# Odd attention interleaved with its gate projections, and modulation blocks respread, in a two-block transformer kernel

**Profile.** One profiled execution on the slowest core, in us unless ns is written; L12 is line 12 of the kernel. 1 busy time (PEld: TensorE's weight loads), 2 busy tenths in 40 slices (PEclk: granted clock), 3 DMA queues, 4 the chain that ended last, 5 costly groups with the idle time before them and its releaser, 6 DMA issues. The chain is left out here.

```text
span 1515.0 us, 23045 instructions
## 1 busy us (share of the span) xinstructions
PE 1454.8 (96%) x9543; PEld 1236.2 (82%) x9554; DVE 770.1 (51%) x1281; ACT 616.6 (41%) x1131; POOL 290.6 (19%) x217
## 2 busy tenths in 40 slices
PE   7999999889999989999999999999999999999997
PEld 6978899477755668888888887888998779899997
DVE  6685434455379454223322234864544876455453
ACT  4445543354268443221122223442443564343342
POOL 2003463041000021111012111444500131021121
PEclk9999999799999999999999999999999999999999
DMA  8614555865100133223222233232450344556441
GB/s 235 212 46 166 205 196 205 319 252 221 69 0 1 56 138 141 103 77 141 83 84 94 96 110 116 84 111 83 143 192 28 132 149 177 212 178 226 167 164 46
DMA packets 36127, 206.87 MB, mean 137 GB/s; under 512 B 4968, under 2 KB 9496, under 8 KB 14904
## 3 DMA queue, kind: packets, MB, share of 16 engines
q1 hardware_dynamic: 32832, 199.58, 36.3%
q10 hardware_dynamic: 2376, 3.04, 1.0%
q0 software_dynamic: 816, 2.78, 0.6%
HBM read 202.76 MB, written 2.62 MB: 136 GB/s over the span
## 5 line engine op out<-in xcount | busy, mean ns | idle before, releaser
L639 DVE TENSOR_TENSOR w_split<-ring,w_split 128x1024 fp32r<-128x1024 f32 (+1 forms) x140 | 187.8, 1344 | 363.4 <-ACT w_split L634 363.3
L634 ACT ACTIVATE w_split<-ring 128x1024 fp32r<-128x1024 f32 (+1 forms) x140 | 157.7, 1132 | 391.0 <-PE lin L2019 342.4
L2017 PE MATMUL lin<-hn_hi,w_split 128*128 128x512 f32 (+1 forms) x768 | 265.7, 346 | 0.0
L2019 PE MATMUL lin<-hn_hi,w_split 128*128 128x512 f32 (+1 forms) x768 | 264.1, 344 | 0.0
L2018 PE MATMUL lin<-hn_lo,w_split 128*128 128x512 f32 (+1 forms) x728 | 248.5, 341 | 0.0
L2017 PEld LDWEIGHTS lin<-hn_hi,w_split 128*128 128x128 f32 x768 | 145.6, 190 | 18.3 <-issue 1.3
L2019 PEld LDWEIGHTS lin<-hn_hi,w_split 128*128 128x128 f32 x768 | 145.6, 190 | 17.4
L2018 PEld LDWEIGHTS lin<-hn_lo,w_split 128*128 128x128 f32 x728 | 138.1, 190 | 15.8 <-issue 0.5
L2018 PE MATMUL lin<-hid_split,w_split 128*128 128x512 f32 (+1 forms) x348 | 121.4, 349 | 0.0
L584 POOL TENSOR_TENSOR hn<-hn 128x256 f32<-128x256 f32 (+1 forms) x36 | 43.7, 1213 | 332.7 <-ACT hn L731 332.3
L598 POOL CAST hid_split<-arena 128x512 fp32r<-128x512 f32 (+1 forms) x44 | 25.1, 570 | 421.9 <-DVE arena L1136 421.9
(11 more groups left out here) (496 smaller groups left out, 3119.7 us busy)
## 6 DMA issues: line engine op xcount, KB each, us to landing
ring<-ada_in SPq DMA_DIRECT2D x48, 1024.0 KB, 5.0
ring<-ssm_in_in SPq DMA_DIRECT2D x24, 1024.0 KB, 4.8
ring<-od_in_in SPq DMA_DIRECT2D x12, 1024.0 KB, 5.5
ring<-ffn0a_in_in SPq DMA_DIRECT2D x11, 1024.0 KB, 4.9
ring<-ffn0b_in_in SPq DMA_DIRECT2D x11, 1024.0 KB, 4.8
ring<-ffn1a_in_in SPq DMA_DIRECT2D x11, 1024.0 KB, 7.5
ring<-ffn1b_in_in SPq DMA_DIRECT2D x11, 1024.0 KB, 5.0
ring<-ev_in_in SPq DMA_DIRECT2D x9, 1024.0 KB, 13.2
```

Source lines behind the costliest of these rows:

```text
L634: act.activation(parts[:, 0], w, ACT.Copy).then_inc(sig("w_high"), 1)
L639: dve.tensor_tensor(parts[:, 1], w, parts[:, 0].bitcast(F32), ALU.subtract).then_inc(sig("w_low"), 1)
L2017: mm(lin[0:m, tile % RING, 0:width], hi, x_hi, start=kt == 0, stop=False)
L2019: ins = mm(lin[0:m, tile % RING, 0:width], lo, x_hi, start=False, stop=kt == kts - 1)
```

**Timings so far.**

| what | value |
|---|---|
| time, median of 3 runs | 1516.27 us (1510.02 to 1516.72) |
| profiled execution: time, span | 1516.81 us, 1515.0 us |
| TensorE busy | 1454.8 us (96% of the span) |
| VectorE, ScalarE, GpSimd busy | 51%, 41%, 19% |
| DMA | 206.87 MB, mean 137 GB/s |
| mean granted TensorE clock | 0.98 of full speed |
| odd input units 2 to 23, TensorE | about 185 to 255 us |
| odd attention up to its output projection | about 255 to 320 us |

**Task.**

```python
def odd_layer(hn, rel_bias, w_in, w_out, q_g, k_g):
    q, k, v, gate, qi, ki, wi = split_cols(hn @ w_in, ODD_SPLITS)   # 1024, 256, 256, 1024, 512, 64, 8
    q = rms_norm(q.reshape(bsz, L, C_HEADS, C_HEAD_DIM), q_g)       # 8 heads of 128, 2 key heads
    k = rms_norm(k.reshape(bsz, L, C_KV_HEADS, C_HEAD_DIM), k_g)
    ...
    att = dsa_attention(q, k, v, qi, ki, wi, rel_bias)
    return (att * jax.nn.silu(gate)) @ w_out

def dsa_attention(q, k, v, qi, ki, wi, rel_bias):                  # per block of 128 queries
    rel = relu(einsum('bqhd,bsd->bqhs', qi_blk, ki) * IDX_DIM ** -0.5)
    score = einsum('bqhs,bqh->bqs', rel, w_blk)                     # causal mask
    _, idx = lax.top_k(score, topk)                                 # 64 keys of each query
    ...
    p = softmax(q k^T * Dh ** -0.5 + bias, on the chosen keys)
    return einsum('bqhgk,bqkhd->bqhgd', p, v_sel)

# second block, for each of two layers and for each of two condition vectors:
mod = silu(c) @ ada_w[i] + ada_b[i]                                 # 1024 x 6144, needs no activation of the first block
```

**Modification.** The input units and the attention of the odd layer become one loop over units 2 to 23. Behind the units stand, one by one: an `ada` block, the index products (units 4 to 9, before at every second unit), the value transposes, the head sums of squares one head at a time, the head norm rows (17), the scores (18, 19) and the first three transposes of the probabilities (22). The first six gate tiles leave PSUM by Copy in place of Silu, and one Silu works on them together later. Four modulation blocks move into the even layer, two behind `s5_in` and two ahead of its scores, with their loads ahead of the last two blocks of `ev_in`. The weight stream of the odd layer alternates one `od_in` with two `ada`, then one with one. At both feed-forward layers two `ada` blocks go ahead of the first two input blocks in the stream, where all four stood behind them; TensorE's order there is unchanged. The number of modulation blocks and of all other products is unchanged.

```diff
@@ -56,15 +56,18 @@
 
 
 STREAM = [
-    ("ev_in", 9, 2 * KT * P), ("glu", 2, 4 * 4 * P), ("ev_out", 4, 2 * KT * P), ("od_in", 1, 2 * KT * P),
-    ("ada", 3, 2 * KT * P), ("od_small", 1, KT * SMALL), ("od_in", 1, 2 * KT * P), ("ada", 1, 2 * KT * P),
-    ("od_in", 10, 2 * KT * P), ("ada", 20, 2 * KT * P), ("od_out", 4, 2 * KT * P),
+    ("ev_in", 7, 2 * KT * P), ("ada", 4, 2 * KT * P), ("ev_in", 2, 2 * KT * P), ("glu", 2, 4 * 4 * P),
+    ("ev_out", 4, 2 * KT * P), ("od_in", 1, 2 * KT * P), ("ada", 3, 2 * KT * P), ("od_small", 1, KT * SMALL),
+    ("od_in", 2, 2 * KT * P), ("ada", 1, 2 * KT * P),
+    *[(name, n, 2 * KT * P) for _ in range(6) for name, n in (("od_in", 1), ("ada", 2))],
+    *[(name, 1, 2 * KT * P) for _ in range(3) for name in ("od_in", "ada")], ("ada", 1, 2 * KT * P),
+    ("od_out", 4, 2 * KT * P),
     ("qkv", 2, 2 * KT * P), ("ada", 4, 2 * KT * P), ("qkv", 4, 2 * KT * P), ("w_o", 4, 2 * KT * P),
-    ("ffn0a_in", 2, 2 * KT * P), ("ada", 4, 2 * KT * P), ("ffn0a_in", FH - 2, 2 * KT * P),
+    ("ada", 2, 2 * KT * P), ("ffn0a_in", 2, 2 * KT * P), ("ada", 2, 2 * KT * P), ("ffn0a_in", FH - 2, 2 * KT * P),
     ("ffn0a_out", KT, FH * P), ("ffn0b_in", FH, 2 * KT * P), ("ffn0b_out", KT, FH * P),
     ("ssm_dt", 1, KT * 2 * M_HEADS), ("ssm_in", 1, 2 * KT * P), ("ada", 2, 2 * KT * P), ("ssm_in", 23, 2 * KT * P),
     ("ada", 10, 2 * KT * P), ("ssm_out", 8, DT_ * P),
-    ("ffn1a_in", 2, 2 * KT * P), ("ada", 4, 2 * KT * P), ("ffn1a_in", FH - 2, 2 * KT * P),
+    ("ada", 2, 2 * KT * P), ("ffn1a_in", 2, 2 * KT * P), ("ada", 2, 2 * KT * P), ("ffn1a_in", FH - 2, 2 * KT * P),
     ("ffn1a_out", KT, FH * P), ("ffn1b_in", FH, 2 * KT * P), ("ffn1b_out", KT, FH * P),
 ]
 SLOT = 2 * KT * P
@@ -90,7 +93,7 @@
 AUX_TILES = [
     ("bias", 1), ("norm0", 2), ("s5_bt", 8), ("qk_norm0", 1), ("s5_bu", 4), ("s5_k", 4), ("over_qk_norm0", 3), ("v_tok0", 1),
     ("scores0", 6), ("s5_y", 2), ("probs0", 8), ("out0", 4),
-    ("norm1", 2), ("wi", 1), ("index", 6), ("kq_norm1", 1), ("over_kq_norm1", 5), ("v_tok1", 1), ("scores1", 6), ("probs1", 8),
+    ("norm1", 2), ("wi", 1), ("index", 6), ("v_tok1", 1), ("kq_norm1", 1), ("over_kq_norm1", 5), ("scores1", 6), ("probs1", 8),
     ("out1", 8),
     ("norm2", 2), ("rope_k", 1), ("v_tok2", 2), ("rope", 2), ("norm3", 2),
     ("norm4", 2), ("ssm_rows", 1), ("bc_tok", 4), ("bx_tok", 4), ("xc_tok0", 2), ("xc_tok1", 2), ("states0", 2),
@@ -1577,6 +1580,7 @@
             copies(act, "s5_k", 4, lambda ps: ps.rearrange("p (a b) -> p a b", a=2),
                    lambda n: kmat[:, 2 * n:2 * n + 2, :])
             copies(act, "v_tok0", 1, lambda ps: ps[:, 0:L], lambda n: v_tok.rearrange("p a b -> p (a b)"))
+            ada_copies(act, 0, 1)
             ev_tiles(10, 12)
             softmax_exps(act, own, 0, (lg0, lg1), small, True)
             ev_tiles(12, 14)
@@ -1631,6 +1635,22 @@
                 if kt == 5:
                     weights_hi(act, "od_in", 2)
             weights_hi(act, "od_in", 3)
+            def row_exps(qt):
+
+                act.wait_ge(sig("maxima1"), qt + 1)
+                logits = (lh0, lh1)[qt]
+                for h in range(OD_HEADS):
+                    ins = act.activation(logits[:, h, :], logits[:, h, :], ACT.Exp, bias=small[:, 2 + qt, h:h + 1],
+                                         accum_out=small[:, 6 + qt, h:h + 1])
+                ins.then_inc(sig("exps1"), 1)
+
+            def turned_probs(heads):
+
+                for h in heads:
+                    tile = aux_of["probs1"] + h
+                    full(act, "aux", tile)
+                    frees(act.activation(pt1[:, h, :], aux[:, tile % AUX, 0:3 * P], ACT.Copy), "aux", tile)
+
             into = [ki] + [qi[:, n] for n in range(4)] + [k1[:, n] for n in range(2)] + \
                 [v1[:, n] for n in range(2)] + [q1[:, n] for n in range(8)] + [gate1[:, n] for n in range(8)]
             for n, dst in enumerate(into):
@@ -1643,34 +1663,41 @@
                     act.activation(ki[64:P], lin[0:64, tile % RING, 0:L], ACT.Copy)
                     frees(act.activation(wi_rows, lin[64:SMALL, tile % RING, 0:L], ACT.Copy), "lin", tile)
                 else:
-                    frees(act.activation(dst, lin[:, tile % RING, 0:L], ACT.Silu if n >= 17 else ACT.Copy), "lin", tile)
-                if n == 4:
-                    ada_copies(act, 0, 1)
-                if n >= 6 and n % 2 == 0 and (n - 6) // 2 < 6:
-
-                    m = (n - 6) // 2
+                    frees(act.activation(dst, lin[:, tile % RING, 0:L], ACT.Silu if n >= 23 else ACT.Copy), "lin", tile)
+                if n == 17:
+                    roots(act, "kq_norm1", 20, 1.0 / P)
+                if n == 20:
+                    row_exps(0)
+                if n == 21:
+                    row_exps(1)
+                if n == 22:
+                    for m in range(RING):
+                        taken(act, "lin", lin_of["od_in"] + 21 - m)
+                    act.activation(gate1[:, 0:6], gate1[:, 0:6], ACT.Silu)
+                    turned_probs(range(3))
+                    weights_hi(act, "od_out", 0)
+                if n == 23:
+                    weights_hi(act, "od_out", 1)
+                if 5 <= n < 11:
+                    m = n - 5
                     tile = aux_of["index"] + m
                     full(act, "aux", tile)
                     if m >= 2:
                         act.wait_ge(sig("rel_used"), m - 1)
                     frees(act.activation(rel[:, m % 2], aux[:, tile % AUX], ACT.Relu, scale=64 ** -0.5), "aux", tile)
-            taken(act, "lin", lin_of["od_in"] + 23)
-            own.mark(act.activation(sq1[:, 0:2, :], k1, ACT.Square))
-            act.activation(sq1[:, 2:10, :], q1, ACT.Square).then_inc(sig("squares_qk1"), 1)
-            ada_copies(act, 1, 1)
-            roots(act, "kq_norm1", 20, 1.0 / P)
-            copies(act, "v_tok1", 1, lambda ps: ps, lambda n: v_tok1.rearrange("p a b -> p (a b)"))
-            ada_copies(act, 2, 2)
-            softmax_exps(act, own, 1, (lh0, lh1), small, False)
-            ada_copies(act, 4, 1)
-            copies(act, "probs1", OD_HEADS, lambda ps: ps[:, 0:3 * P], lambda h: pt1[:, h, :])
-            ada_copies(act, 5, 1)
-            weights_hi(act, "od_out", 0)
-            weights_hi(act, "od_out", 1)
+                if n in (5, 6) or 9 <= n < 17:
+                    m = n - 5 if n < 9 else n - 7
+                    taken(act, "lin", lin_of["od_ki"] + n)
+                    act.activation(sq1[:, m, :], dst, ACT.Square).then_inc(sig("squares_qk1"), 1)
+                if n == 10:
+                    copies(act, "v_tok1", 1, lambda ps: ps, lambda n: v_tok1.rearrange("p a b -> p (a b)"))
+                if n in (4, 8, 12, 16, 23):
+                    ada_copies(act, {4: 1, 8: 2, 12: 3, 16: 4, 23: 5}[n], 1)
+            turned_probs(range(3, OD_HEADS))
             for n in range(OD_HEADS):
                 taken(act, "aux", aux_of["out1"] + n)
                 act.activation(q1_hi[:, n, :], q1[:, n, :], ACT.Copy).then_inc(sig("q1_high"), 1)
-                if n % 4 == 3:
+                if n in (1, 5):
                     weights_hi(act, "od_out", 2 + n // 4)
             second_block_scalar(act, own)
 
@@ -1932,8 +1959,9 @@
                 tile = aux_of["out1"] + n
                 full(dve, "aux", tile)
                 frees(tt(q1[:, n, :], aux[:, tile % AUX, 0:L], gate1[:, n, :], ALU.mult), "aux", tile)
-                if n:
-                    q1_low(n - 1)
+                if n > 1:
+                    q1_low(n - 2)
+            q1_low(KT - 2)
             q1_low(KT - 1)
             modulations(dve, own, 0, 6)
 
@@ -2091,10 +2119,10 @@
                                      start=kt == terms[0], stop=kt == terms[-1])
                 fills(ins, "aux")
 
-            def head_rows(name, groups, parts):
+            def head_rows(name, groups, parts, first=0, end=None):
 
                 pe.wait_ge(sig("roots_wide" if parts == 2 else name), 1)
-                for n in range(groups):
+                for n in range(first, groups if end is None else end):
                     tile = aux_of["over_" + name] + n // 2
                     if n % 2 == 0:
                         begin("aux", tile)
@@ -2137,7 +2165,7 @@
             def ev_unit(m):
 
                 n, j = divmod(m, 2)
-                b = block_of["ev_in"] + n
+                b = blocks_of["ev_in"][n]
                 if j == 0:
                     pe.wait_ge(w_in[b % RING], 16 * (b // RING + 1))
                 tile = lin_of["ev_in"] + m
@@ -2204,6 +2232,7 @@
             s5_in(0)
             ev_unit(13)
             s5_in(1)
+            ada(2)
             def tokens(name, src, n_src):
                 tile = aux_of[name]
                 begin("aux", tile)
@@ -2231,8 +2260,8 @@
                 fills(ins, "aux")
 
 
-            def scores(layer, q, k):
-                for n in range(6):
+            def scores(layer, q, k, tiles=range(6)):
```

(86 more changed lines are left out.)

**Predicted.** TensorE, busy for 96% of the span, was taken to set the end almost everywhere. Gains of 13 us in the odd attention and 2 us in the feed-forward layers took 1516 to about 1501 us; predicted 1502 us, range 1494 to 1512.

**Outcome.** The edit saved 1.6% of the run time.

The changed kernel takes 1494.39 us, the median of four runs (1489.27 to 1494.96); the kernel before took 1514.51 us over four runs. The ratio is 0.9844, with a 95% interval of 0.9822 to 0.9866: 1.6% faster. The medians lie 20.1 us apart.

A forecast was written before the change was run, and what follows sets the result against it.

The forecast's parts named there:

- The rivals of the loop: Odd attention, from the follow-up forecasts: lighter load carries the gain (10 us or more), or loads made it long (15 us).
- The ceiling: Odd attention: 11.5 us of TensorE idle time and some 10 us of low clock, about 21 us at most to win.
- The tail: Odd attention's end: last five transposes, outputs, VectorE products and output projection's start stay exposed, so 13 of 21 us won.
- The move of four blocks: Odd to even layer: four modulation blocks take 3.66 us of TensorE, leaving one layer and entering the other, nothing net.
- The feed-forward term: Both feed-forward layers: earlier load removes a 3.62 us wait and a similar smaller one, counted as 2 us.
- The overlap: Feed-forward layers: the norm chain covers part of the removed waits for modulation weights, so only 2 us counted.
- The strongest way to the other side: Odd loop: loads or ScalarE stall TensorE at most of 14 units, 28 us lost, about 1530 us; chance of slower 0.08.
- The mechanism of the loop: Odd attention: work put behind units that keep TensorE busy keeps the clock high and covers most waits, 13 us.

**Why the prediction fell short.**

**The main cause** of the measured 1.6% is that the steps of the odd attention now have input units between them. With this loop in place and all modulation blocks kept in the odd layer, the same matmuls of that layer (1061 and 1063 records) took 117.0 us where they had taken 137.7 us: 11.1 us less idle time, and 9.6 us less busy time, at a clock of 1.00 in place of 0.90. After what the output projection gives back, some 16 us of the 23 us between the profiled executions are the loop's, and 7 us come from the new order of the feed-forward loads. The rivals of the loop are ruled out by runs. Loading only a quarter of each modulation block of the odd attention gained about 0.3% and put other waits in place of the loads. Putting only the modulation blocks among the units, with the attention behind them, made the kernel 0.6% slower. Moving only four blocks to the even layer gained about 0.4%, and with the loop in place the ratio to the kernel before was 0.9836 without that move and 0.9844 with it, the same within the intervals.

**The ceiling was right.** The prediction said that 11.5 us of idle time and some 10 us of low clock, 21 us in all, could be won in the odd attention. The loop won 20.7 us of them.

**The tail was over-sized.** I took 13 of the 21 us, leaving 8 us for the last transposes, the outputs and the start of the output projection, and for a wait of the transposes behind unit 22. That wait did not come: the transposes there start with no idle time in front of them. What was given back lies behind the loop, in the output projection, which took 29.9 us in the changed kernel and 31.0 us with all blocks kept in the odd layer, where it had taken 26.0 us. In the latter kernel 21.0 us were gained up to the output projection and 5.0 us given back in it, so the net gain was 16.0 us (175.70 to 159.69 us from the first odd unit to the norm), not 13.

**The move of four blocks cost nothing net, as said**, though not in the way that was said: the even layer grew by 5.7 us, 2 us more than the 3.66 us of the blocks. One unit behind them ran at a clock of about 0.75 (4.90 us, where its neighbour took 3.70 us at 1.00), and a group had to be summed as well. The loop became 6.0 us shorter for it (122.67 us, against 128.69 us with the blocks kept there).

**The feed-forward term was mis-sized most, and it is the step that failed.** In both feed-forward layers two modulation blocks are now loaded ahead of the first input weights. I counted 2 us for that, as the waits of 3.62 us and of a smaller one would be partly covered by the norm chain. They were worth 7 us: with the old order of these loads put back in the changed kernel, the stretch from the first modulation block among the units of `w_o` to the end was 970.5 us, against 963.6 us. The overlap that I had counted on was hardly there. In the first layer the norm chain has the first unit ready 2.3 us after the transposes begin, and with the wait that unit began after 6.1 us; after the change only 0.37 us of idle time shows there. In the second layer the wait of 2.41 us stood in front of the norm's sums, so the chain could not run beside it; the sums took 1.87 us behind the wait, at a clock of 0.50, and take 1.02 us without it. What a wait costs beyond its length is not fixed: with a quarter of each load in the odd attention, a wait of 2.26 us stood at the same place and the sums behind it took 1.05 us, at a clock of 1.00.

**The loads did not stall the loop.** The strongest way to the other side was that weights, or ScalarE in its order, would hold TensorE up at most of 14 units. The loads reached 356 GB/s in 20 us and TensorE's idle time in the loop was 0.3 us of 111.

The sum was thus 13 and 2 us where 16 and 7 were measured in the profiled executions; the medians lie 20.1 us apart. The mechanism of the loop held, with the tail over-sized by some 3 us; the overlap in the feed-forward layers did not hold.

On the clock, the granted clock was 1.00, the 2.4 GHz level, throughout the loop, and 0.50, the 1.2 GHz level, in parts of the old sequence. The Trainium skill ("TensorE: Matmul & The Clock Gate", section "Loop structure matters more than you think") advises a loop in which matmuls follow one another while loads go on beside them; the trace agrees. Not every low clock stood behind a wait for loads: between 260 and 264 us of the kernel before the clock was 0.50 while TensorE was busy for 4.00 of 4.00 us, behind a wait of 0.50 us for ScalarE and with single-column matmuls running.

**What to carry to other kernels.**

Where an engine takes its work in program order, a chain of short dependent steps can be cut up and put between units of work that depend on nothing in it; here that won 16 us net. Filling the same chain with work that has its own loads to wait for hid less, and taking that filling away without putting units there was worse than leaving it (0.6% slower). When such a stretch is priced, count the low clock beside the idle time, read from the granted clock of each window: here it was nearly half of the gain. A wait for weights right in front of a norm or a unit is to be counted in full until a row shows what else would have ended as late; here two such waits, of 3.62 and 2.41 us, were worth 7 us.

**What was not expected of the hardware.**

The stretch that the changed kernel gives back begins where VectorE forms the low parts of the attention's output while GpSimd forms those of the next weights. VectorE in the changed kernel (start, duration, instruction):

```profile
297.00 0.42 DVE L1956 TENSOR_TENSOR q_lo<-arena,q_hi 128x256 fp32r<-128x256 f32 x1
297.34 0.42 DVE L1961 TENSOR_TENSOR arena<-aux,arena 128x256 f32<-128x256 f32 x1
297.67 2.26 DVE L1956 TENSOR_TENSOR q_lo<-arena,q_hi 128x256 fp32r<-128x256 f32 x1
```

GpSimd at the same time, in the same kernel:

```profile
297.25 2.41 POOL L642 TENSOR_TENSOR w_split_od<-ring,w_split_od 128x1024 fp32r<-128x1024 f32 x1 [2.62 <-ACT w_split_od L637]
301.75 2.39 POOL L642 TENSOR_TENSOR w_split_od<-ring,w_split_od 128x1024 fp32r<-128x1024 f32 x1 [2.10 <-ACT w_split_od L637]
```

The same subtraction takes 0.42 us alone and 2.26 us where it meets GpSimd's, ending (299.9 us) just after it does (299.7 us). Later two subtractions begun at 301.52 us took 2.90 us together beside the instruction of 301.75 us. Behind them TensorE shows its one wait in the output projection:

```profile
304.47 0.39 PE L2045 MATMUL lin<-q_hi,w_split_od 128*128 128x256 f32 x1 [1.86 <-DVE q_lo L1956]
```

The operation in between, which reads PSUM and on-chip memory, keeps its 0.42 us in spite of GpSimd. The Trainium skill ("SBUF — State Buffer", section "Who interferes with whom") says that a VectorE instruction with two inputs in that memory contends with a GpSimd instruction that reads it, that the port pair which they share is an exclusive lock, and that the order of issue decides who is blocked; these rows agree.

The change did not bring this meeting about. VectorE in the kernel before:

```profile
315.12 2.23 DVE L1929 TENSOR_TENSOR q_lo<-arena,q_hi 128x256 fp32r<-128x256 f32 x1
319.42 2.38 DVE L1929 TENSOR_TENSOR q_lo<-arena,q_hi 128x256 fp32r<-128x256 f32 x1 [0.41 <-ACT q_hi L1672]
```

GpSimd at the same time, in the kernel before:

```profile
312.23 4.83 POOL L639 TENSOR_TENSOR w_split_od<-ring,w_split_od 128x1024 fp32r<-128x1024 f32 x2 [66.34 <-ACT w_split_od L634]
319.16 2.36 POOL L639 TENSOR_TENSOR w_split_od<-ring,w_split_od 128x1024 fp32r<-128x1024 f32 x1 [2.09 <-ACT w_split_od L634]
```

There the first of them falls in front of the output projection, where TensorE waits 3.6 us for VectorE's products. In the changed kernel that wait is gone and 1.86 us of waiting stand inside the output projection; behind it, from 304.5 to 310 us, the granted clock is 0.69, where the kernel before had 0.91 in the first 3.7 us of its output projection. So part of the 3.9 us by which this stretch is longer is a wait that moved over its start. That the meeting makes up the 3.9 us is read from the rows and was not tried by itself.
